# Who squares the residual stream behind the hybrid mixer and behind attention: GpSimd, or ScalarE and VectorE

## The chip, the core and the metric

One core of a Trainium2 chip runs the whole kernel as one program. The metric is device time in microseconds (us), the median of several executions. The engines run side by side, each with its own instruction queue, and meet only at semaphores: TensorE (PE in the profile, PEld for its weight loads), VectorE (DVE), ScalarE (ACT), GpSimd (POOL) and SyncE (SP), which here only issues transfers. On-chip data lie in SBUF (128 partitions), matmul results in PSUM.

## What is computed

A decoder trunk of two layers on 256 tokens of 1024 features, in float32. Shortened, the reference is:

```
for i in range(2):
    h = h + 0.5 * swiglu(rms_norm(h), gate, up, down)         # inner width 2816
    hn = rms_norm(h)
    h = h + (hybrid SSD/RG-LRU mixer(hn) if i == 0 else differential attention(hn)) @ w_out
    h = h + 0.5 * swiglu(rms_norm(h), gate, up, down)
return rms_norm(h)
```

rms_norm(h) = h * rsqrt(mean over the 1024 features of h*h + eps) * w. The sum of squares over the features, one number per token, is what the change is about.

## The kernel before

h is kept feature-major: 8 tiles h[:, d, :] of 128 features by 256 tokens. There are six phases, numbered n = 0 to 5: ffn, hybrid, ffn, ffn, attention, ffn; n = 6 stands for the final norm. Each phase ends with an output part that adds a product to the eight tiles of h one by one.

**Weights.** Every weight block (128 x 1024, or 128 x 1408 in a down projection) goes through a ring of four slots. SP loads it into `raw` once the slot's previous block has been split; ScalarE writes its rounded half `whi` (`split_hi`, L180) once TensorE has done with the block four earlier; VectorE writes the rest, `wlo` = raw - whi (`split_lo`, L185). TensorE multiplies whi with both halves of the activations and wlo with the high half: `multiply` (L196, L197, L200) in the mixers, `multiply_wide` (L212, L215) in the ffn phases. `convert_hi` and `convert_lo` do two blocks (a pair).

**Activations.** When a tile h[d] has been updated, ScalarE writes xn hi (`residual_hi`, L280: h times the norm weight, rounded) and VectorE xn lo (`residual_lo`, L289). The scale 1/rms is applied behind the first matmuls, so the next phase starts as soon as xn is there; its first matmuls wait for xn lo tile by tile. TensorE multiplies `sumsq` with a matrix of ones (`token_sums`, L337) after the first pair of the phase; `token_rms` (L347) and `token_scale` (L351) follow.

**Squares.** For n = 1 to 6 GpSimd does `residual_square` for every tile: at d = 0 sumsq = h*h (L313), else sq = h*h (L316) and sumsq = sumsq + sq (L320).

**Order.** Each engine's order is written out by hand. In the hybrid's output ScalarE does `convert_hi` of a pair and then `residual_hi` of one tile, d = 0 to 5; tiles 6 and 7 are handed to the next phase, which does tile 6, converts its first pair, does tile 7, converts its second pair. VectorE's `out_tile` waits for the product, adds it to h (`add_residual`, L357), does `convert_lo` of a pair, then `residual_lo`. In attention's output all goes by pairs of tiles: ScalarE converts a pair of blocks and does `residual_hi` twice; VectorE's `out_pair` does two `add_residual`, `convert_lo`, two `residual_lo`. `out_pair(0)` and `out_pair(1)` lie in attention; `out_pair(2)`, `convert_lo` of the ffn's first pair, `out_pair(3)`, and `convert_lo` of its second pair follow in the next phase. ScalarE has the same order: `residual_hi` 4 and 5, `convert_hi`, `residual_hi` 6 and 7, `convert_hi`, `token_rms`.

Of the kernel before, what the change touches and what calls it, by code (L numbers as in the profile page):

```python
# [22 lines left out]
DT, FT = D // P, FF // P  # L23
TC = T // P
F32, F32R, BF16 = mybir.dt.float32, mybir.dt.float32r, mybir.dt.bfloat16
ALU, ACT, AX = mybir.AluOpType, mybir.ActivationFunctionType, mybir.AxisListType.X
# [38 lines left out]
def norm_weight(phases, n):  # L65

    if n == len(phases):
        return VEC["final_norm"]
    kind, i = phases[n]
    if kind == "ffn":  # L70
        return VEC["norm_ff1" if i % 2 == 0 else "norm_ff2"] + DT * (i // 2)
    return VEC["norm_mix"] + DT * (0 if kind == "hyb" else 1)


def trunk(nc, a, out, phases=PHASES):
    ctx = ExitStack()
    with ctx:
        def sb(name, shape, dt=F32):
            return ctx.enter_context(nc.sbuf_tensor(name, shape, dt))

        def sem(name):
            return ctx.enter_context(nc.semaphore(name))
# [5 lines left out]
        h = sb("h", [P, DT, T])  # L88
# [3 lines left out]
        rms = sb("rms", [P, T])  # L92
        sq = sb("sq", [P, T])
        sumsq = sb("sumsq", [P, T])
# [31 lines left out]
        s_sq = sem("s_sq")  # L126
        s_acc = sem("s_acc")
# [4 lines left out]
        s_stat = sem("s_stat")  # L132
        s_rms = sem("s_rms")
        s_rb = sem("s_rb")
# [132 lines left out]
        def fresh(eng, n, d):  # L267

            if n == 0:
                eng.wait_ge(s_x[d // 2], 16)  # L270
            else:
                eng.wait_ge(s_h, DT * (n - 1) + d + 1)

        def residual_hi(act, n, d):
            fresh(act, n, d)
            w = norm_weight(phases, n) + d
            if n == len(phases):
                act.activation(fin[:, d, :], h[:, d, :], ACT.Copy, scale=vec[:, w:w + 1]).then_inc(s_fw, 1)
                return
            act.activation(xn[:, d, 0, :], h[:, d, :], ACT.Copy, scale=vec[:, w:w + 1]).then_inc(s_xhi, 1)  # L280

        def residual_lo(dve, n, d):
            if n == len(phases):
                return
            if n:
                dve.wait_ge(s_h, DT * (n - 1) + d + 1)
            dve.wait_ge(s_xhi, DT * n + d + 1)
            w = norm_weight(phases, n) + d
            dve.scalar_tensor_tensor(xn[:, d, 1, :], h[:, d, :], vec[:, w:w + 1],  # L289
                                     xn[:, d, 0, :].bitcast(F32), ALU.mult, ALU.subtract).then_inc(s_xlo, 1)  # L290

        xsq = arena[:, 4096:4096 + DT * T].rearrange("p (d t) -> p d t", d=DT)

# [11 lines left out]
        def squares_before(n):  # L305
            return n - 1

        def residual_square(pool, n, d):

            fresh(pool, n, d)  # L310
            if d == 0:
                pool.wait_ge(s_stat, n)
                pool.tensor_tensor(sumsq[:], h[:, d, :], h[:, d, :], ALU.mult).then_inc(s_acc, 1)  # L313
                return
            pool.wait_ge(s_acc, DT * squares_before(n) + d)
            pool.tensor_tensor(sq[:], h[:, d, :], h[:, d, :], ALU.mult).then_inc(s_sq, 1)  # L316
            if n == len(phases) and d == DT - 1:
                return
            pool.wait_ge(s_sq, (DT - 1) * squares_before(n) + d)
            pool.tensor_tensor(sumsq[:], sumsq[:], sq[:], ALU.add).then_inc(s_acc, 1)  # L320

        def sums_bank(n):
            wide_phase = n == len(phases) or phases[n][0] == "ffn"
            return banks[4 if wide_phase else 2][:, 0:T]
# [96 lines left out]
        def ffn_scalar(act, n, i, before):  # L421
# [18 lines left out]
            for g in range(2):  # L440
                before[g]()
                if p0 + g == 0:
                    for d in range(1, DT):
                        residual_hi(act, 0, d)
                    split_hi(act, 0, 0, DT, 0)
                    input_squares(act, 0)
                    split_hi(act, 1, 1, DT, 0)
                    for d in (2, 4, 6):
                        input_squares(act, d)
                else:  # L450
                    convert_hi(act, p0 + g, DT, n > 0)
# [9 lines left out]
            for e in range(DT):  # L461
                if e < 2:
                    corrections(p0 + FT - 2 + e, e)
                    silu(hb + FT - 2 + e, e)
                    hidden_hi(hb + FT - 2 + e, e, FT - 2 + e)
                else:
                    residual_hi(act, n + 1, e - 2)
                convert_hi(act, p0 + FT + e, KD)
            return [lambda: residual_hi(act, n + 1, DT - 2), lambda: residual_hi(act, n + 1, DT - 1)]

        def ffn_vector(dve, n, i, before):
# [33 lines left out]
            for g in range(2):  # L505
                before[g]()
                if p0 + g == 0:
                    for d in range(1, DT):
                        residual_lo(dve, 0, d)
                    split_lo(dve, 0, 0, DT)  # L510
                    split_lo(dve, 1, 1, DT)
                    input_sums(dve)
                else:
                    convert_lo(dve, p0 + g, DT)
# [19 lines left out]
        def down_out(dve, n, d):  # L534
            p = first[n] + FT + d
            dve.wait_ge(s_blk, 2 * p + 2)
            if n:
                dve.wait_ge(s_acc, DT * squares_before(n) + d + 1)
            acc = wide(0, d % 2)
            dve.scalar_tensor_tensor(h[:, d, :], acc[:, T:2 * T], 0.5, h[:, d, :], ALU.mult, ALU.add).then_inc(s_hr, 1)  # L540
            dve.wait_ge(s_hr, hidden_before(n) // FT * DT + d + 1)
            dve.scalar_tensor_tensor(h[:, d, :], acc[:, 0:T], 0.5, h[:, d, :], ALU.mult, ALU.add).then_inc(s_h, 1)  # L542
            residual_lo(dve, n + 1, d)
# [384 lines left out]
        def hyb_vector(dve, n, i, before):  # L928
# [231 lines left out]
            def out_tile(d, between=lambda: None):  # L1160
                p = p0 + 18 + d
                dve.wait_ge(s_blk, 2 * (p0 + 18) + OUT_BLOCKS.index((d, 1)) + 1)
                add_residual(dve, n, d, half(p, 0), 1.0)
                between()
                residual_lo(dve, n + 1, d)
# [537 lines left out]
        @block.gpsimd  # L1703
        def _(pool):
            for n in range(len(phases) + 1):
                for d in range(DT) if n else ():
                    residual_square(pool, n, d)
                if n == 0:
                    pool.wait_ge(s_gu, 4)
                    if any(kind == "hyb" for kind, _ in phases):  # L1710
                        hyb_weights(pool)
                    pool.dma_start(lamin, a["lam"]).then_inc(s_lamin, 16)
                if n < len(phases) and phases[n][0] != "ffn":
                    {"hyb": hyb_gpsimd, "att": att_gpsimd}[phases[n][0]](pool, n)
# [61 lines left out]
```

## Time and profile before

| | |
|---|---|
| median of 3 runs | 1093.44 us (1093.12 to 1094.49) |
| the profiled execution's own time | 1091.18 us |
| its span, first to last instruction | 1089.0 us |
| TensorE's granted clock over the span | 0.984 of full speed |
| busy: PE, DVE, ACT, POOL | 97%, 75%, 56%, 10% |
| hybrid's output and the start of phase 2 | about 355 to 402 us of the span |
| attention's output and the start of phase 5 | about 868 to 902 us |

All rows are of one execution. A time in front of a row is its start in us from the span's start; the second number is its length. "x2" says that two instructions that follow each other are shown in one row. In brackets stand the idle time of the engine ahead of the row and the instruction that ended it. Consecutive instructions of an engine overlap a little, so two VectorE instructions of 0.42 us start 0.34 us apart.

### The profile page before, as it was taken

To read this page: it belongs to the slowest core of one execution; us is meant where nothing else is said; L and a number is where in the kernel's file an instruction comes from. 1 tells how busy PE (TensorE), PEld (TensorE's weight loads), DVE (VectorE), ACT (ScalarE), POOL (GpSimd) and SP (SyncE) were. 2 spreads that over 40 slices of the span, in tenths; PEclk is the share of its full clock that TensorE was granted. 3 is DMA by queue.
4 is the path that set the end of the run, shared out by engine and by line. 5 is a ranking of instruction groups with operands and counts; after the bars stand their busy time and mean duration, and the time that the engine had idled before them with its cause. 6 is when DMAs were issued, how large, how long until landed. Compare 5 with 4: busy or idle time off the path is not lost.

```text
span 1089.0 us, 18413 instructions
## 1 busy us (share of the span) xinstructions
PE 1056.4 (97%) x6649; PEld 949.1 (87%) x6649; DVE 814.0 (75%) x1127; ACT 608.7 (56%) x964; POOL 104.4 (10%) x111
## 2 busy tenths in 40 slices
PE   9999999998998999999999999999999989999996
PEld 7888888897888998888888888888899988888885
DVE  6888765799889768887666888766599477888653
ACT  6555544666986445555535555544456746555442
POOL 0200012000131420000111000012000050000011
PEclk9999999998998999999999999999999999999998
DMA  9866676557433556667755666685465445666671
GB/s 254 215 193 193 184 218 177 149 144 210 118 110 107 173 169 192 193 191 209 204 160 157 192 192 192 185 222 164 121 166 161 116 137 173 193 192 200 191 188 39
DMA packets 365601, 189.07 MB, mean 174 GB/s; under 512 B 5840, under 2 KB 364512, under 8 KB 365552
## 3 DMA queue, kind: packets, MB, share of 16 engines
q1 hardware_dynamic: 365296, 187.84, 60.9%
q0 software_dynamic: 256, 0.59, 0.3%
q8 instruction: 29, 0.48, 0.2%
q14 instruction: 20, 0.16, 0.0%
HBM read 186.81 MB, written 1.06 MB: 173 GB/s over the span
## 4 chain that ended last, share of the span: by engine, by line
PE 85%; DVE 9%; ACT 4%; issue 2%; DMA 1%; SPq 0%; DVEq 0%; ACTq 0%
PE psum L212 44%; PE psum L215 23%; PE psum L196 5%; PE psum L200 5%; PE psum L197 4%; DVE wlo L185 3%; DVE arena L953 2%; DVE xn L289 1%; PE psum L1313 1%; ACT whi L180 1%; DMA raw<-in_ffn_gate 1%; DVE arena L941 0%; DVE arena L1037 0%; ACT xn L280 0%; DVE arena L1043 0%
## 5 line engine op out<-in xcount | busy, mean ns | idle before, releaser
L185 DVE TENSOR_TENSOR wlo<-raw,whi 128x1024 fp32r<-128x1024 f32 (+1 forms) x324 | 424.1, 1329 | 67.6 <-ACT whi L180 66.3
L180 ACT ACTIVATE whi<-raw 128x1024 fp32r<-128x1024 f32 (+1 forms) x322 | 351.7, 1113 | 28.5 <-PE psum L200 21.9
L212 PE MATMUL psum<-xn,whi 128*128 128x512 f32 x1408 | 356.1, 394 | 4.9 <-DVE xn L289 4.0
L212 PEld LDWEIGHTS psum<-xn,whi 128*128 128x128 f32 x1408 | 254.5, 190 | 52.6 <-DVE xn L289 5.6
L215 PEld LDWEIGHTS psum<-xn,wlo 128*128 128x128 f32 x1408 | 192.2, 190 | 13.7
L215 PE MATMUL psum<-xn,wlo 128*128 128x256 f32 x1408 | 196.4, 282 | 0.0
L212 PE MATMUL psum<-hid,whi 128*128 128x512 f32 x704 | 171.8, 391 | 0.0
L212 PEld LDWEIGHTS psum<-hid,whi 128*128 128x128 f32 x704 | 128.1, 189 | 24.0
L196 PE MATMUL psum<-xn,whi 128*128 128x256 f32 x480 | 125.2, 296 | 3.0 <-ACT arena L1453 2.2
L197 PE MATMUL psum<-xn,whi 128*128 128x256 f32 x480 | 122.2, 290 | 0.0
L196 PEld LDWEIGHTS psum<-xn,whi 128*128 128x128 f32 x480 | 95.3, 199 | 7.1 <-issue 3.1
L433 ACT ACTIVATE arena<-arena 128x256 f32<-128x256 f32 x88 | 36.9, 419 | 111.8 <-DVE arena L484 111.8
L215 PEld LDWEIGHTS psum<-hid,wlo 128*128 128x128 f32 x704 | 92.9, 191 | 4.9
L197 PEld LDWEIGHTS psum<-xn,whi 128*128 128x128 f32 x480 | 95.5, 199 | 0.2
L215 PE MATMUL psum<-hid,wlo 128*128 128x256 f32 x704 | 94.4, 282 | 0.0
L280 ACT ACTIVATE xn<-h,vec 128x256 fp32r<-128x256 f32 x48 | 23.3, 505 | 122.7 <-DVE h L542 101.4
L437 ACT ACTIVATE hid<-arena 128x256 fp32r<-128x256 f32 x88 | 36.8, 418 | 88.6 <-DVE arena L489 88.6
L494 DVE TENSOR_TENSOR hid<-arena,hid 128x256 f32 (+1 forms) x88 | 37.4, 425 | 59.8 <-ACT hid L437 59.8
L200 PE MATMUL psum<-xn,wlo 128*128 128x256 f32 x480 | 69.2, 288 | 0.0
L313 POOL TENSOR_TENSOR sumsq<-h 128x256 f32<-128x256 f32 x6 | 4.6, 765 | 626.1 <-DVE h L542 496.2
L200 PEld LDWEIGHTS psum<-xn,wlo 128*128 128x128 f32 x480 | 64.1, 198 | 0.0
L484 DVE TENSOR_TENSOR arena<-arena,rb 128x512 f32<-128x512 f32 x88 | 60.9, 692 | 3.1
(204 smaller groups left out, 991.4 us busy)
## 6 DMA issues: line engine op xcount, KB each, us to landing
raw<-in_ffn_gate SPq DMA_DIRECT2D x88, 512.0 KB, 3.8
raw<-in_ffn_up SPq DMA_DIRECT2D x88, 512.0 KB, 3.9
raw<-in_ffn_down SPq DMA_DIRECT2D x64, 704.0 KB, 4.8
raw<-in_hyb_w_in SPq DMA_DIRECT2D x36, 512.0 KB, 4.4
raw<-in_dif_w_qkv SPq DMA_DIRECT2D x24, 512.0 KB, 4.2
raw<-in_hyb_w_out SPq DMA_DIRECT2D x16, 512.0 KB, 4.4
raw<-in_dif_w_o SPq DMA_DIRECT2D x8, 512.0 KB, 4.1
hid<-cs_rows SPq DMA_DIRECT2D x4, 512.0 KB, 6.1
```

The lines of the kernel that those rows point to most:

```text
L180: act.activation(whi[:, s, 0:k * P], raw[:, s, 0:k * P], ACT.Copy).then_inc(s_whi, 1)
L185: dve.tensor_tensor(wlo[:, s, 0:k * P], raw[:, s, 0:k * P], whi[:, s, 0:k * P].bitcast(F32), ALU.subtract).then_inc(s_wlo, 1)
L196: pe.matmul(acc, hi[:, j, :], x[:, t, 0, :], start=start and j == 0, stop=False)
L197: pe.matmul(acc, hi[:, j, :], x[:, t, 1, :], start=False, stop=False)
L200: mm = pe.matmul(acc, lo[:, j, :], x[:, k0 + j, 0, :], start=False, stop=stop and j == k - 1)
L212: pe.matmul(acc, hi[:, j, :], x[:, t, :, :], start=start and j == 0, stop=False)
L215: mm = pe.matmul(acc[:, T:2 * T], lo[:, j, :], x[:, k0 + j, 0, :], start=False, stop=stop and j == k - 1)
L280: act.activation(xn[:, d, 0, :], h[:, d, :], ACT.Copy, scale=vec[:, w:w + 1]).then_inc(s_xhi, 1)
L433: act.activation(act_g[:, g, :], gu[:, g, 0, :], ACT.Silu).then_inc(s_silu, 1)
L437: act.activation(hid[:, bass.ds(j, 1), 0, :].rearrange("p a t -> p (a t)"), hu[:, g, :], ACT.Copy).then_inc(s_hhi, 1)
L484: dve.tensor_tensor(gu[:, g, :, :], gu[:, g, :, :], rb2, ALU.mult).then_inc(s_gn, 1)
L494: dve.tensor_tensor(v[:, 1, :], hu[:, g, :], v[:, 0, :].bitcast(F32), ALU.subtract).then_inc(s_hlo, 1)
```

## The change

For the phases behind the hybrid mixer and behind attention (n = 2 and n = 5) GpSimd does no squares. ScalarE squares each tile directly behind its xn hi, into `sumsq` at d = 0 and else into `sq` or `rms` in turn; VectorE adds the square to `sumsq` directly behind its xn lo. The other phases keep GpSimd.

```diff
@@ residual_hi
             act.activation(xn[:, d, 0, :], h[:, d, :], ACT.Copy, scale=vec[:, w:w + 1]).then_inc(s_xhi, 1)
+            scalar_square(act, n, d)
@@ residual_lo
             dve.scalar_tensor_tensor(xn[:, d, 1, :], h[:, d, :], vec[:, w:w + 1],
                                      xn[:, d, 0, :].bitcast(F32), ALU.mult, ALU.subtract).then_inc(s_xlo, 1)
+            vector_sum(dve, n, d)
@@
+        def by_scalar(n):
+            return 0 < n and phases[n - 1][0] != "ffn"
+        def sq_slot(d):
+            return (sq, rms)[d % 2][:]
         def residual_square(pool, n, d):
+            if by_scalar(n):
+                return
@@
+        def scalar_square(act, n, d):
+            if not by_scalar(n):
+                return
+            fresh(act, n, d)
+            if d == 0:
+                act.wait_ge(s_stat, n)
+                act.wait_ge(s_rb, n)
+                act.activation(sumsq[:], h[:, d, :], ACT.Square).then_inc(s_acc, 1)
+                return
+            act.wait_ge(s_acc, DT * squares_before(n) + max(d - 1, 1))
+            act.activation(sq_slot(d), h[:, d, :], ACT.Square).then_inc(s_sq, 1)
+        def vector_sum(dve, n, d):
+            if not by_scalar(n) or d == 0:
+                return
+            dve.wait_ge(s_acc, DT * squares_before(n) + d)
+            dve.wait_ge(s_sq, (DT - 1) * squares_before(n) + d)
+            dve.tensor_tensor(sumsq[:], sumsq[:], sq_slot(d), ALU.add).then_inc(s_acc, 1)
```

## Rows read from the trace of the kernel before

**Rows 1.** Waits of TensorE: engine, line, releaser: us in total, times, longest.

```profile
PE psum L196 <- DVE hid L1102: 2.0, 1, 2.0
PE psum L766 <- DVE small L1090: 1.6, 1, 1.6
...
PE psum L1366 <- DVE arena L1596: 1.0, 1, 1.0
```

**Rows 2.** Hybrid's output: length, PE, PEld, DVE, ACT, POOL busy, clock, DMA share, GB/s.

```profile
356.00:400.00 44.00, 43.97 (x353) 42.98 (x352) 30.02 (x32) 19.48 (x24) 20.29 (x15) 1.00 0.58 169
```

**Rows 3.** Timelines of PEld and ScalarE at the start of phase 2.

```profile
397.06 0.19 PEld L212 LDWEIGHTS psum<-xn,whi 128*128 128x128 f32 x1 [0.46 <-DVE xn L289]
398.34 1.28 ACT L347 ACT_TABLE_LOAD   x1
```

**Rows 4.** Timeline of TensorE, end of attention's output, start of phase 5.

```profile
887.78 1.63 PE L212 MATMUL psum<-xn,whi 128*128 128x512 f32 x6
892.55 0.50 PE L212 MATMUL psum<-xn,whi 128*128 128x512 f32 x1 [3.15 <-DVE xn L289]
893.43 0.50 PE L212 MATMUL psum<-xn,whi 128*128 128x512 f32 x1 [0.37 <-DVE xn L289]
...
894.78 3.52 PE L212 MATMUL psum<-xn,whi 128*128 128x512 f32 x8
```

**Rows 5.** Timeline of VectorE, attention's output.

```profile
874.99 0.76 DVE L357 SCALAR_TENSOR_TENSOR h<-psum,h 128x256 f32<-128x256 f32 x2 [2.83 <-PE psum L200]
875.66 3.08 DVE L185 TENSOR_TENSOR wlo<-raw,whi 128x1024 fp32r<-128x1024 f32 x2
...
879.95 0.74 DVE L357 SCALAR_TENSOR_TENSOR h<-psum,h 128x256 f32<-128x256 f32 x2
880.61 3.20 DVE L185 TENSOR_TENSOR wlo<-raw,whi 128x1024 fp32r<-128x1024 f32 x2
...
885.37 0.74 DVE L357 SCALAR_TENSOR_TENSOR h<-psum,h 128x256 f32<-128x256 f32 x2
886.44 1.36 DVE L289 SCALAR_TENSOR_TENSOR xn<-h,vec,xn 128x256 fp32r<-128x256 f32 x2 [0.33 <-ACT xn L280]
887.73 3.29 DVE L185 TENSOR_TENSOR wlo<-raw,whi 128x1024 fp32r<-128x1024 f32 x2
890.95 0.74 DVE L357 SCALAR_TENSOR_TENSOR h<-psum,h 128x256 f32<-128x256 f32 x2
892.01 1.36 DVE L289 SCALAR_TENSOR_TENSOR xn<-h,vec,xn 128x256 fp32r<-128x256 f32 x2 [0.32 <-ACT xn L280]
```

**Rows 6.** Timeline of VectorE, hybrid's output.

```profile
390.76 0.48 DVE L289 SCALAR_TENSOR_TENSOR xn<-h,vec,xn 128x256 fp32r<-128x256 f32 x1 [0.65 <-ACT xn L280]
391.64 2.42 DVE L185 TENSOR_TENSOR wlo<-raw,whi 128x1024 fp32r<-128x1024 f32 x2 [0.40 <-ACT whi L180]
```

**Rows 7.** Timeline of GpSimd, hybrid's output.

```profile
367.16 1.52 POOL L316 TENSOR_TENSOR sq<-h 128x256 f32<-128x256 f32 x1 [2.02 <-DVE h L357]
...
390.20 0.61 POOL L316 TENSOR_TENSOR sq<-h 128x256 f32<-128x256 f32 x1 [2.56 <-DVE h L357]
```

**Rows 8.** Stretch of attention's output, columns as in rows 2.

```profile
870.00:900.00 30.00, 26.48 (x187) 24.61 (x187) 21.70 (x25) 12.21 (x18) 15.62 (x15) 0.94 0.48 137
```

**Rows 9.** The page's costliest groups: busy, mean ns of one, idle before them.

```profile
L433 ACT ACTIVATE arena<-arena 128x256 f32<-128x256 f32 x88 | 36.9, 419 | 111.8 <-DVE arena L484 111.8
...
L494 DVE TENSOR_TENSOR hid<-arena,hid 128x256 f32 (+1 forms) x88 | 37.4, 425 | 59.8 <-ACT hid L437 59.8
```

**Rows 10.** Timeline of ScalarE, attention's output.

```profile
864.22 0.27 ACT L1475 ACTIVATE arena<-psum 128x128 f32<-128x128 f32 x1
...
885.82 0.91 ACT L280 ACTIVATE xn<-h,vec 128x256 fp32r<-128x256 f32 x2 [4.51 <-DVE h L357]
886.63 1.99 ACT L180 ACTIVATE whi<-raw 128x1024 fp32r<-128x1024 f32 x2
```

**Rows 11.** Stretch of 1 us behind the stall, columns as in rows 2.

```profile
895.00:896.00 1.00, 1.00 (x3) 0.77 (x3) 1.00 (x1) 0.00 (x0) 0.52 (x1) 0.50 0.04 13
```

## The prediction

> **What bounds the kernel now.** I read first the page's busy times, then the waits of TensorE, then the timelines of the two outputs that the change touches. TensorE is busy for 97% of the span by the page, so work taken from or given to another engine counts only where TensorE stands still for it. It waits inside the two mixers too, for instance 1.0, 1.6 and 2.0 us at three lines [rows 1]; the change does not touch those waits, but they tell of the clock below. Behind hybrid's output it hardly does. TensorE, ScalarE and VectorE are busy there for 43.97, 19.48 and 30.02 of 44 us [rows 2], and the only wait of phase 2's first matmuls is 0.46 us for xn lo of tile 7 [rows 3]. Behind attention's output it does: of phase 5's first eight matmuls six run, the seventh comes 3.15 us late, and the eighth loses another 0.37 [rows 4]. Both wait for VectorE's xn lo. So the place to cost is VectorE's queue from 874.99 to 893.4 us.
>
> What holds it up? The add to h at 890.95 follows the split of two blocks with no idle time in its row, and tile 6's product was there: the matmuls at 887.78 that follow it had begun. Its cycle from add to add was 4.96, 5.42 and 5.58 us [rows 5]. In it a pair of `wlo` takes 3.08 to 3.29 us and a pair of xn lo 1.36 [rows 5]. In hybrid's output the same pair of `wlo` takes 2.42 us at 391.64, where GpSimd is nearly done with that tile; xn lo alone is 0.48 [rows 6]. GpSimd's square is stretched too, to 1.52 us at 367.16 beside a `wlo`, from 0.61 at 390.20, where VectorE waits for ScalarE [rows 7]. So the two engines hold each other up, instruction by instruction, and GpSimd is busy for 15.62 of the 30 us at attention's output [rows 8].
>
> **What the change removes.** 30 GpSimd instructions, 15 in each output. In attention's output I take 2.42 us for a pair of `wlo` (2.34 from its start to the next instruction's) and 0.48 for an xn lo (0.40), the lengths without GpSimd [rows 6]. The adds to h stay as they are: a pair takes 0.74 to 0.76 us beside a busy GpSimd, which is two of 0.42 that overlap [rows 5]. The Trainium skill (GPSIMD Engine Reference, Key points) says that GpSimd shares its SBUF interfaces with VectorE and contends with instructions that have two SBUF inputs; the adds take one input from PSUM, so the trace agrees.
>
> **What it adds.** Eight squares to ScalarE and seven sums to VectorE in each output. No square of this shape stands in the trace; ScalarE's one-input work of 128x256 without a scale from memory is 0.42 us, VectorE's two-input work 0.425 [rows 9]. Behind another instruction they take some 0.35 and 0.34. A square might need its function table: in attention the squares at 864.22 [rows 10] run behind square roots, and no load stands in the timeline until 902.59, so none comes at n = 5. At n = 2 the table is that of the gelu; a load is 1.28 us [rows 3]. ScalarE has 24.5 of 44 us free there [rows 2], so even at one load the cost is nothing, and also 8 x 0.35 = 2.8 us of squares and 7 x 0.34 = 2.4 of sums lie beside TensorE's work. In that output the last xn hi waits for the last product, not for the squares: tile 6's square is some 5 us earlier. So I put the hybrid's side at 0; without that cover it could cost 0.35 us (a square ahead of tile 7's xn hi).
>
> **The waits.** Square d waits for sum d-2, behind which stand ScalarE's next xn hi and conversions; VectorE has issued that sum before it adds to tile d (hybrid) or in the pair before, so it is free. Sum d waits for square d; behind it stand the next xn lo and `wlo`. That one is on the path below. `token_sums` comes a whole pair of blocks behind the last sum, and no DMA is moved; SP's loads wait for `wlo`, which comes earlier.
>
> **The sum at attention's output**, from the first add at 874.99, whose product sets it:
> - first cycle: adds 0.67, `wlo` 2.34, two xn lo 0.80, one sum 0.34 = 4.15, so the next adds start at 879.14 (before 879.95)
> - second: 0.67 + 2.34 + 0.80 + 0.68 = 4.49, to 883.63 (before 885.37); tile 4's and 5's products must be there, and are: of the last four blocks, 24 matmuls at 0.12 us each, two follow them ahead of 887.78, so they end at 882.0
> - third, through ScalarE: 0.45 from add to xn hi (885.82 less 885.37), then xn hi, square, xn hi, square at 0.40 + 0.35 + 0.40 + 0.35 = 1.50, the first conversion 1.05 (1.99 for two that overlap) [rows 10], 0.11 to VectorE, `wlo` 2.34 = 5.45, to 889.08. Before it was 890.95: 1.87 earlier. Tile 7's product ends at about 887.9, so it does not hold the adds.
> - tail: xn lo of tile 7 ended 2.42 behind the adds (893.37). Now xn hi 6 at +0.45, the square, xn hi 7 at +1.20 to 1.71, xn lo 7 from 1.82 to 2.30: 0.12 less.
>
> Together TensorE's eighth matmul comes 2.0 us earlier, at about 891.4. Bounds: the shares of GpSimd in the five pairs on the path are (3.08 + 3.20 + 3.29 - 3 x 2.34) plus about 1.5 for the xn lo, some 4 us; the new instructions take back 2. A square at 0.51 (as xn hi) or sums with a wait of 0.1 each would cost 0.3 to 0.7 more; the gain is between 1.3 and 2.2.
>
> **The clock.** Right behind that stall the granted clock is 0.50, that is 1.2 GHz [rows 11], and eight matmuls of 512 columns take 3.52 us [rows 4]; at the pace of the six at 887.78 they would take 2.1. With the narrow ones around them this costs about 1.5 us. TensorE had stood still for 3.15 + 0.37 us. The other falls in the windows of 1 us of attention and hybrid follow stalls of 2.0 us or more, and one a stall of 1.6 with matmuls of one column behind it; one of 1.0 us has none [rows 1]. New stalls here: 889.4 to 890.7 and 890.9 to 891.4, together 1.8 us with a matmul between. That is just under the nearest rows, with dense work on both sides. I take it that the clock stays at 2.4 GHz; 1.5 us more are gained, 3.5 in all. The Trainium skill (TensorE: Matmul & The Clock Gate, part 1) says that the matmul at which the clock changes differs from run to run of one kernel; no row of a single execution can show it, and by it the stall of 1.8 us falls in some runs and not in others, between -2.0 and -3.5. That is a reason to widen, not to move, the number.
>
> **The rivals.**
> - *The clock falls all the same.* For it: the 1.6 us stall before a fall. Only the stall's 2.0 us is gained: 1091.4.
> - *The stall is held by something else.* If tile 7's path is relieved but a square, its wait or a conversion keeps VectorE as late, 0.5 us is left: 1092.9. For it: in the third cycle ScalarE, with 1.50 us of four instructions ahead of the conversion, sets the end, and VectorE idles some 0.5 us.
> - *VectorE's length is not GpSimd's doing* but that of ScalarE or the transfers beside it. Then `wlo` stays at 3.2, five sums come ahead of the last adds (1.7 us), and sum 6 and square 6 come ahead of xn lo 7 (0.8): 2.5 us slower, 1095.9. It decides once less than 2 of the 4 us go. Against it: GpSimd's own instructions stretch at the same moments, and in hybrid's output the pair shortens when GpSimd is done, with ScalarE and transfers as before.
>
> **How the numbers follow.** The profiled execution took 1091.18 us with a span of 1089.0, 2.3 us below the median of the runs; the sum gives a span of 1085.5, and against the median 1093.44 - 3.5 = 1089.9. Chances: clock stays 0.50, clock falls 0.27, little left 0.15, slower 0.08. A change within 0.2% (2.2 us) is about what this measurement can't tell from none. The first case is faster; of the second about a third; the third is the same: faster 0.58, same 0.34, slower 0.08. The range takes in the first three with their spreads (a gain of 2.2 with 2.3 by the clock, if more than the one slow stretch goes, for the first): 1088.9 to 1093.6; the likeliest case alone is 1089.0 to 1090.8.
>
> **What would show it.** After: no GpSimd work between 340 and 400 or 870 and 900 us; `wlo` pairs of 2.4 and xn lo of 0.48 in attention's output; adds near 879.1, 883.6, 889.1; a wait of TensorE for xn lo of about 1.3 + 0.5 us; granted clock 1.00 behind it; hybrid's output unchanged in length, with at most one table load more. I am wrong if `wlo` stays above 3 us, if squares take over 0.5, or if phase 2's first matmuls wait over 0.5 us.

## The result and the profile after

The changed kernel took 1087.2 us, the median of 5 executions from 1086.41 to 1088.16; the kernel before 1093.12 us (5, from 1091.16 to 1094.49). The ratio is 0.9944, its 95% interval 0.9932 to 0.9956: faster by 0.56%, between 4.8 and 7.4 us. Forecast were 1089.9 and a range from 1088.9. Timed again, the same kernel had a median of 1089.1 (below), so part of the miss is spread; part is not.

VectorE's timeline at attention's output, changed kernel (line numbers are 1 to 32 higher from L280 on: L389 is the add to h, L290 xn lo, L352 the sum), answers to [rows 5]:

```profile
874.58 0.76 DVE L389 SCALAR_TENSOR_TENSOR h<-psum,h 128x256 f32<-128x256 f32 x2 [2.83 <-PE psum L200]
875.25 2.35 DVE L185 TENSOR_TENSOR wlo<-raw,whi 128x1024 fp32r<-128x1024 f32 x2
877.51 0.88 DVE L290 SCALAR_TENSOR_TENSOR xn<-h,vec,xn 128x256 fp32r<-128x256 f32 x2
878.31 0.42 DVE L352 TENSOR_TENSOR sumsq<-sumsq,rms 128x256 f32<-128x256 f32 x1
878.64 0.75 DVE L389 SCALAR_TENSOR_TENSOR h<-psum,h 128x256 f32<-128x256 f32 x2
...
883.04 0.75 DVE L389 SCALAR_TENSOR_TENSOR h<-psum,h 128x256 f32<-128x256 f32 x2
884.12 0.48 DVE L290 SCALAR_TENSOR_TENSOR xn<-h,vec,xn 128x256 fp32r<-128x256 f32 x1 [0.33 <-ACT xn L280]
...
886.00 2.36 DVE L185 TENSOR_TENSOR wlo<-raw,whi 128x1024 fp32r<-128x1024 f32 x2 [0.33 <-ACT whi L180]
888.28 0.75 DVE L389 SCALAR_TENSOR_TENSOR h<-psum,h 128x256 f32<-128x256 f32 x2
```

The cycles from add to add are now 4.06, 4.40 and 5.24 us, where they were 4.96, 5.42 and 5.58. A pair of `wlo` is 2.35 instead of 3.08 to 3.29, a pair of xn lo 0.88 instead of 1.36. In the third cycle VectorE waits for ScalarE's conversion: 0.33 us at 886.00. ScalarE's part of that cycle:

```profile
883.50 0.51 ACT L280 ACTIVATE xn<-h,vec 128x256 fp32r<-128x256 f32 x1 [2.88 <-DVE h L389]
883.91 0.40 ACT L344 ACTIVATE sq<-h 128x256 f32<-128x256 f32 x1
884.22 0.49 ACT L280 ACTIVATE xn<-h,vec 128x256 fp32r<-128x256 f32 x1
884.62 0.40 ACT L344 ACTIVATE rms<-h 128x256 f32<-128x256 f32 x1
884.92 1.99 ACT L180 ACTIVATE whi<-raw 128x1024 fp32r<-128x1024 f32 x2
```

TensorE at the start of phase 5, which answers to [rows 4]:

```profile
887.34 1.55 PE L212 MATMUL psum<-xn,whi 128*128 128x512 f32 x6
889.89 0.50 PE L212 MATMUL psum<-xn,whi 128*128 128x512 f32 x1 [1.00 <-DVE xn L290]
890.62 0.50 PE L212 MATMUL psum<-xn,whi 128*128 128x512 f32 x1 [0.23 <-DVE xn L290]
...
891.90 2.00 PE L212 MATMUL psum<-xn,whi 128*128 128x512 f32 x8
...
894.94 2.20 PE L212 MATMUL psum<-xn,whi 128*128 128x512 f32 x8
```

The stall of 3.15 + 0.37 us is 1.00 + 0.23, and the eight matmuls behind it, 3.52 us long before, take 2.00: the clock did not fall. The last row is the first matmul behind `token_sums`; it comes 7.60 us behind the six matmuls, where before (887.78 to 899.33) it was 11.55.

The two outputs as stretches, answering to [rows 2] and [rows 8]:

```profile
356.00:400.00 44.00, 43.97 (x351) 42.94 (x351) 27.33 (x39) 22.27 (x32) 0.00 (x0) 1.00 0.60 171
870.00:900.00 30.00, 28.77 (x208) 26.74 (x206) 22.37 (x36) 18.44 (x30) 0.00 (x0) 1.00 0.49 141
```

In hybrid's output VectorE works 2.7 us less although it has the sums too, and TensorE is as busy as before. VectorE's add there still waits for TensorE, and tile 7's xn lo still takes 0.48 us behind ScalarE's xn hi:

```profile
383.16 0.42 DVE L389 SCALAR_TENSOR_TENSOR h<-psum,h 128x256 f32<-128x256 f32 x1 [2.33 <-PE psum L200]
...
395.75 0.48 DVE L290 SCALAR_TENSOR_TENSOR xn<-h,vec,xn 128x256 fp32r<-128x256 f32 x1 [0.65 <-ACT xn L280]
```

No function table was loaded for the squares: ScalarE's timeline has none between 341 and 397.87 us, where the one for the square root stands as before, and none at attention's output before 898.20.

### The profile page after: what moved, and what is told of

Its sections match the earlier page's. It is cut to its first block and busy times, and to the rows that moved or that the text cites. A ratio compares the mean times of both kernels' runs of the same rounds, so it can differ in the third digit from the quotient of the medians.

```text
span 1084.6 us, 18427 instructions
## 1 busy us (share of the span) xinstructions
PE 1053.5 (97%) x6649; PEld 946.5 (87%) x6649; DVE 808.5 (75%) x1141; ACT 613.2 (57%) x980; POOL 68.5 (6%) x81
## 5 line engine op out<-in xcount | busy, mean ns | idle before, releaser
L185 DVE TENSOR_TENSOR wlo<-raw,whi 128x1024 fp32r<-128x1024 f32 (+1 forms) x324 | 418.3, 1311 | 68.7 <-ACT whi L180 67.1
L280 ACT ACTIVATE xn<-h,vec 128x256 fp32r<-128x256 f32 x48 | 23.6, 504 | 117.2 <-DVE h L574 101.4
L512 DVE TENSOR_TENSOR arena<-psum,arena 128x512 f32<-128x512 f32 x88 | 60.2, 684 | 3.2 <-ACT arena L460 3.2
```

Of the source, the lines that this page charges most:

```text
L185: dve.tensor_tensor(wlo[:, s, 0:k * P], raw[:, s, 0:k * P], whi[:, s, 0:k * P].bitcast(F32), ALU.subtract).then_inc(s_wlo, 1)
L512: dve.tensor_tensor(gu[:, g, :, :], wide_parts(g)[0], cor[:, g, :, :], ALU.add).then_inc(s_gu, 1)
```

## Experiments

Differences in us with an interval are the ratio and its interval, less one, times 1093.4.

### Which output brings the gain, and how far does the kernel before vary

The kernel before, run again unchanged:

> The kernel before, unchanged, timed like the others, to see how much of the 5.9 us is the spread of its own executions. Theory A (the path behind attention gains 4.0 us in the two profiles, and the rest is that the profiled execution of before was a fast one): median within 0.7 us of 1093.1, spans from 1089 to 1092.5, granted clock from 0.981 to 0.985, the faster ones at the higher clock. Rival B (hybrid's output or a later phase gains too, unseen): spans of before all near 1089 to 1090.

1092.13 us (12 executions, 1091.18 to 1095.7), ratio to before 0.9997 (0.9986 to 1.0009). So one unchanged kernel moves over 4.5 us from execution to execution, and the profiled ones (spans 1089.0 and 1089.2) lie at its fast end. That is more than theory A allowed: the median is 1.0 us below 1093.1 and the spans reach 1093.5. The time goes with TensorE's granted clock: the eight executions up to 1093.2 us have 0.984 to 0.987 over their span, the four from 1093.85 us on 0.980 or 0.981. The intervals below, for 5 to 7 executions of the changed kernel and its variants, reach 1.3 to 1.8 us to either side.

```diff
-            return 0 < n and phases[n - 1][0] != "ffn"
+            return 0 < n and phases[n - 1][0] == "att"
```

> The change in attention's output alone; hybrid's squares stay with GpSimd. Theory A (all of the gain is at attention's output): 1087.2 within 0.7 us. Rival B (the hybrid's side has the 1.9 us that the two profiles do not show): 1089 or more.

1088.56 us (5), ratio 0.9953 (0.9939 to 0.9967). Its own number falls between the two expectations, but it is the same as the changed kernel's within both intervals, and its profile has the same stall of 1.00 + 0.23 us, with the same cycles from add to add (4.07, 4.40 and 5.23 us). What makes that profiled execution the slowest of the five, 1090.12 us, lies ahead of this output: its first add comes at 878.24 us, in the changed kernel's profile at 874.58.

```diff
-            return 0 < n and phases[n - 1][0] != "ffn"
+            return 0 < n and phases[n - 1][0] == "hyb"
```

> The change in hybrid's output alone. Theory A: no difference to before, within 0.7 us; the first eight matmuls of phase 2 wait 0.3 to 0.5 us for xn lo as before. Rival B: 1.5 to 2 us faster.

1093.51 us (12), ratio 1.0005 (0.9995 to 1.0015): nothing. In its profile the weight load of phase 2's eighth matmul waits 0.46 us for xn lo, as before. Rival B falls. All of the gain is at attention's output.

### What the stall costs by the clock

```diff
+            def need_x(t):
+                if n == 5 and t == 6:
+                    for _ in range(10):
+                        pe.matmul(banks[5], hid[:, 0, 0, 0:P], hid[:, 0, :, :], start=True, stop=True)
+                pe.wait_ge(s_xlo, DT * n + t + 1)
-            gate_up(p0, 0, lambda t: pe.wait_ge(s_xlo, DT * n + t + 1), lambda: read_out(pe, p0 - 1))
+            gate_up(p0, 0, need_x, lambda: read_out(pe, p0 - 1))
```

> The kernel before with ten matmuls of 512 columns more (some 2.3 us at full clock, into a PSUM bank that nobody reads) between the sixth and the seventh matmul of phase 5, inside the stall of 3.15 us, so that TensorE does not stand still for long there. The stall's end stays where it is. If the fall of the clock costs what the profile shows, 1.5 us are gained, and the 1 us stretches behind the stall show 1.00. If in typical executions the stall costs more clock than in the profiled one, the gain is 2.5 to 3.5 us. If the clock has nothing to do with the stall: no gain.

1090.4 us (12), ratio 0.9973 (0.9964 to 0.9981), so 3.0 us (2.1 to 3.9) are gained by matmuls whose result nobody reads: more than the 1.5 us of the one profile, and the second of the three cases that were expected. The mean granted clock of these 12 executions is 0.987, and 0.983 in the 29 of the kernel before that were timed with them. TensorE's timeline of this kernel:

```profile
888.69 1.61 PE L212 MATMUL psum<-xn,whi 128*128 128x512 f32 x6
890.14 2.43 PE L410 MATMUL psum<-hid 128*128 128x512 f32 x10
893.50 0.50 PE L212 MATMUL psum<-xn,whi 128*128 128x512 f32 x1 [0.93 <-DVE xn L289]
894.37 0.50 PE L212 MATMUL psum<-xn,whi 128*128 128x512 f32 x1 [0.37 <-DVE xn L289]
```

The seventh matmul comes 4.81 us behind the six, as before (4.77); only the idle time is filled. The clock shows 1.00 in every stretch of 1 us behind it, and the first matmul behind `token_sums` comes at 10.01 us instead of 11.55. From there to the changed kernel's 7.60 it is 2.41 us, the shorter stall itself.

The timed gain was above what one profile showed. So two more profiles of the kernel before were taken:

> One more profile of the kernel before, for what the clock costs behind the stall. From the start of phase 5's first six matmuls to the first matmul behind token_sums it took 11.55, 12.23 and 11.52 us in the three profiles with that stall, and 10.01 with the stall filled. Theory A: again between 11.5 and 12.5. Rival: some executions lose over 2.5 us there (over 12.5), which would be the rest between the profiles' 1.5 to 2.2 and the 2.9 us of the timed comparison.

> As the look before it: between 11.5 and 12.5 us by theory A, over 12.5 by the rival.

It was 12.38 and 11.33 us, the second a little below what was expected. The five profiles with this stall have 11.33, 11.52, 11.55, 12.23 and 12.38, a mean of 11.80, so the fall costs 1.3 to 2.4 us, 1.8 in the mean. Its start moves. In the first of the two:

```profile
890.00:891.00 1.00, 0.00 (x0) 0.00 (x0) 0.67 (x3) 0.69 (x2) 0.61 (x1) 0.91 1.01 296
891.00:892.00 1.00, 0.53 (x1) 0.29 (x1) 1.00 (x2) 1.00 (x2) 0.96 (x1) 0.50 0.85 241
...
896.00:897.00 1.00, 1.00 (x4) 0.81 (x3) 0.00 (x0) 0.00 (x0) 0.00 (x0) 0.50 1.10 332
897.00:898.00 1.00, 1.00 (x5) 0.76 (x5) 0.00 (x0) 0.00 (x0) 0.00 (x0) 0.68 0.64 176
```

Here the clock is low from the stall's last microsecond to 897.7, nearly seven microseconds. In the profile that the prediction rests on it fell only at 894.6, behind the stall, and was back at 898. No profile lost over 2.5 us, so what the timed comparison has above 2.4 us is not explained by them; its interval reaches down to 2.1. None of the five is an execution at 0.980 or 0.981 either (they have 0.982 to 0.988), so what the fall costs in those is not shown.

### Is the rest real

> The changed kernel, unchanged, timed again. Its five executions so far had a median of 1087.2, while the change in attention's output alone had 1088.6, and the two profiles show 4.0 to 4.6 us gained between the first add of attention's output and the scale of phase 5. Theory A (what is above that is spread of the executions): now 1087.5 to 1089, 4.5 to 5.5 us below before. Rival (the last 1 to 2 us are real and come from somewhere else): 1087.2 again or less, 6 us below.

1089.08 us (6, 1087.76 to 1090.12), ratio 0.9959 (0.9942 to 0.9975). The first median was on the fast side; 1087.5 to 1089 had been expected, and this is 0.1 above. Both series together are 11 executions with a median of 1088.1, some 5 us below before.

The two profiles of the changed kernel (1086.41 and 1088.79 us) show where its own executions differ. The cycles at attention's output are the same to 0.02 us, and the way from the six matmuls to the first one behind `token_sums` is 7.60 and 7.61 us. But the first add of that output comes at 874.58 us in one and at 876.95 in the other: all of the 2.4 us is lost ahead of it. Part of it is clock. In both TensorE waits 2.15 us near 781 us, at the start of attention, which the change does not touch; in the first profile the granted clock is back at 1.00 at 786, in the second it is low from 781.3 to 788.1. The same stretch in the two, in this order (columns as in [rows 2]):

```profile
786.00:787.00 1.00, 1.00 (x11) 1.00 (x10) 0.36 (x1) 0.00 (x0) 0.00 (x0) 1.00 1.14 341
786.00:787.00 1.00, 1.00 (x6) 1.00 (x6) 0.79 (x2) 0.00 (x0) 0.00 (x0) 0.50 0.26 75
```

```diff
         def residual_square(pool, n, d):
+            if n == 5:
+                fresh(pool, n, d)
...
+                pool.tensor_tensor(xsq[:, min(d, 1), :], h[:, d, :], h[:, d, :], ALU.mult).then_inc(s_scr, 1)
...
+                    pool.tensor_tensor(xsq[:, 0, :], xsq[:, 0, :], xsq[:, 1, :], ALU.add).then_inc(s_scr, 1)
+                return
             if by_scalar(n):
```

(xsq is a part of the arena that is free there. Left out here: the waits between the two, the test that tile 0 has no sum, and a wait before h is written again.)

> The changed kernel, but GpSimd does the 15 squares and sums at attention's output as well, into scratch that nobody reads, so that its work stands beside ScalarE's and VectorE's. If GpSimd's instructions are what stretches VectorE's: pairs of wlo of 3.0 us or more again, xn lo of 0.8 or more, the first matmul with tile 6 more than 3.5 us late, the clock at 0.50 behind it, and 1093 to 1096 us. If they are not: 1087 to 1089.

1095.81 us (12), ratio 1.0021 (1.0012 to 1.0031). With GpSimd's 15 instructions beside them, VectorE's are long again, the new sums too:

```profile
877.98 3.08 DVE L186 TENSOR_TENSOR wlo<-raw,whi 128x1024 fp32r<-128x1024 f32 x2
880.99 1.35 DVE L291 SCALAR_TENSOR_TENSOR xn<-h,vec,xn 128x256 fp32r<-128x256 f32 x2
882.27 0.41 DVE L362 TENSOR_TENSOR sumsq<-sumsq,rms 128x256 f32<-128x256 f32 x1
882.60 0.74 DVE L399 SCALAR_TENSOR_TENSOR h<-psum,h 128x256 f32<-128x256 f32 x2
883.26 3.20 DVE L186 TENSOR_TENSOR wlo<-raw,whi 128x1024 fp32r<-128x1024 f32 x2
886.39 0.83 DVE L291 SCALAR_TENSOR_TENSOR xn<-h,vec,xn 128x256 fp32r<-128x256 f32 x1
887.14 0.95 DVE L362 TENSOR_TENSOR sumsq<-sumsq,sq 128x256 f32<-128x256 f32 x1
...
892.73 2.35 DVE L186 TENSOR_TENSOR wlo<-raw,whi 128x1024 fp32r<-128x1024 f32 x2
```

and two of GpSimd's beside them:

```profile
885.53 1.41 POOL L324 TENSOR_TENSOR arena<-h 128x256 f32<-128x256 f32 x1
887.02 0.80 POOL L327 TENSOR_TENSOR arena<-arena 128x256 f32<-128x256 f32 x1
```

3.08 and 3.20 are the very numbers of [rows 5], and 1.35 stands beside 1.36. At 892.73 GpSimd is idle, and the pair takes 2.35. The rows fit one waiting for the whole of the other's instruction: GpSimd's square ends at 886.94, 0.48 us behind the pair of `wlo` (886.46); xn lo ends 0.28 us behind that square; the sum ends 0.27 us behind GpSimd's sum (887.82). TensorE's stall is 3.21 + 1.12 us, behind 1.54 us ahead of the six matmuls, and the clock falls. This is the kernel that the third rival of the prediction had in mind (the squares moved, VectorE still slow), and its time is that rival's 1095.9. The way from the first add to the last is 1.73 us longer than before and the tail to the eighth matmul 0.76, where the rival had 1.7 and 0.8. That both fit so closely is in part luck: the third pair of `wlo` is short again, and the small instructions ahead of it are longer than the rival had them. Against the changed kernel only GpSimd's work was added. So it is GpSimd's instructions, and neither ScalarE nor the transfers, that stretch VectorE's.

### What is left of the stall

```diff
+        def late_squares(act, a, b):
+            act.wait_ge(s_h, DT * 4 + b)
+            act.activation(xsq[:, a:b, :], h[:, a:b, :], ACT.Square).then_inc(s_q5, 1)
+        def late_sum(dve, k):
+            dve.wait_ge(s_q5, min(k + 1, 3))
...
+            if k < 3:
+                dve.tensor_tensor(xsq[:, 0:2, :], xsq[:, 0:2, :], xsq[:, 2 * k + 2:2 * k + 4, :],
+                                  ALU.add).then_inc(s_a5, 1)
+            else:
+                dve.tensor_tensor(sumsq[:], xsq[:, 0, :], xsq[:, 1, :], ALU.add).then_inc(s_a5, 1)
...
         def residual_square(pool, n, d):
+            if n == 5:
+                return
...
@@ ScalarE, attention
+            late_squares(act, 0, 4)
-                    lambda: [residual_hi(act, n + 1, d) for d in (6, 7)]]
+                    lambda: [late_squares(act, 4, 6)] + [residual_hi(act, n + 1, d) for d in (6, 7)]
+                    + [late_squares(act, 6, 8)]]
@@ VectorE, attention
-            return [lambda: out_pair(2), lambda: out_pair(3)]
+            return [lambda: [out_pair(2), late_sum(dve, 0)],
+                    lambda: [out_pair(3)] + [late_sum(dve, k) for k in (1, 2, 3)]]
```

(Left out here: the wait of each sum for the one before, and the waits of `token_sums` and of the next adds to h, which now count these sums.)

> The kernel before, with attention's squares by ScalarE in three wide instructions where it stands idle (tiles 0 to 3 behind xn hi 3, tiles 4 and 5 behind the next conversion, 6 and 7 behind xn hi 7) and VectorE's sums in four instructions, one behind xn lo 5 and three behind xn lo 7. GpSimd does none there. The last adds then start at 0.7 us less than in the changed kernel, held by TensorE's last product at about +13.0 us from the first add instead of VectorE (+13.7), and xn lo 7 needs 0.35 less. Expected: the stall of 1.0 + 0.2 us goes nearly wholly, 0.8 to 1.1 us faster than the changed kernel, so 1086.5 to 1088. If the sums, now behind xn lo 7, make token_sums wait, the gain is given back.

1086.83 us (6, 1085.68 to 1089.35), ratio to before 0.9943 (0.9926 to 0.9959). The last adds now wait for TensorE's product, and no longer for VectorE's own queue:

```profile
884.84 2.35 DVE L187 TENSOR_TENSOR wlo<-raw,whi 128x1024 fp32r<-128x1024 f32 x2
887.86 0.76 DVE L378 SCALAR_TENSOR_TENSOR h<-psum,h 128x256 f32<-128x256 f32 x2 [0.67 <-PE psum L202]
888.94 0.88 DVE L291 SCALAR_TENSOR_TENSOR xn<-h,vec,xn 128x256 fp32r<-128x256 f32 x2 [0.33 <-ACT xn L282]
889.74 1.48 DVE L319 TENSOR_TENSOR arena<-arena 128x512 f32<-128x512 f32 x2
```

and TensorE's stall is 0.27 us:

```profile
887.66 1.55 PE L214 MATMUL psum<-xn,whi 128*128 128x512 f32 x6
889.48 0.90 PE L214 MATMUL psum<-xn,whi 128*128 128x512 f32 x2 [0.27 <-DVE xn L291]
```

The first matmul behind `token_sums` comes at 894.21, that is 6.55 us behind the six instead of 7.60: 1.05 us, as expected. The timed medians differ by 2.2 from the changed kernel's in the same comparison, with intervals that overlap, so the profile's microsecond is the better number. This version is ahead of the kernel before by 4.5 to 8.1 us; over the changed kernel its gain is shown by the trace alone.

```diff
+                if n == 5 and t == 6:
+                    for _ in range(4):
+                        pe.matmul(banks[5], hid[:, 0, 0, 0:P], hid[:, 0, :, :], start=True, stop=True)
```

> The changed kernel with four matmuls of 512 columns more (0.9 us, nobody reads them) between the sixth and the seventh of phase 5, in its stall of 1.0 us. If the clock does not fall there any more in any execution, nothing changes: within 0.7 us of the changed kernel. If it falls in some, this is 0.5 to 1.5 us faster in the median.

1088.99 us (7), ratio 0.9962 (0.9948 to 0.9976), within 0.1 us of the changed kernel in the same comparison. The four profiles with the stall of 1.00 + 0.23 us, or with it filled, show 1.00 behind it. So no clock is seen to be left to gain there, within intervals of 1.5 to 1.8 us.

## Why the prediction was right in kind and short in size

- **Where the time lies.** Right. Hybrid's output is worth 0 (its own experiment), attention's all of it.
- **GpSimd and VectorE hold each other up.** Right, and shown by adding GpSimd's work back: the time of the rival that denied it, 1095.9, was met to 0.1 us by the kernel that restores the hold-up. One of its supports is weaker than it was put. The adds to h do not run beside a busy GpSimd for the whole pair: its square starts at 885.86 in the pair from 885.37 to 886.11, so that only the second add has it beside. That one is 0.41 us long in all four pairs, which is enough for what was concluded.
- **The cycles.** Forecast 4.15, 4.49 and 5.45 us, measured 4.06, 4.40 and 5.24; the tail from the last adds to the eighth matmul 2.34 as forecast (2.30 and the start). From the first add to the eighth matmul that is 16.04 us, where 16.4 were forecast and 18.44 were before. Mis-sized are three terms: a pair of `wlo` is 2.35 and not 2.42, which the row at 391.64 had because GpSimd's sum still ran into its start, to 391.85 (taken three times); a square is 0.40, so that the next instruction starts 0.31 behind it and not 0.35; and from the first conversion's start VectorE's `wlo` comes 1.08 us later and not 1.16 (the 0.11 us to VectorE had no row). Path: 2.4 us gained instead of 2.0. That is outside the upper bound of 2.2 that the text gave to this term: it names things that could cost more, and none that could cost less.
- **The clock.** That it would stay up was right, and the stall was even shorter (1.23 us in all, not 1.8). The size, 1.5 us, was read from one execution, and right for it. Five have 1.3 to 2.4, and the timed filler says 3.0 (2.1 to 3.9). The two dearest are those where the clock was low from within the stall until past 897 us. In five profiles of one stall the clock fell inside it or up to 1.2 us behind it, and the loss differed by 1.1 us. The nearest row of the comparison moves as well: the stall of 2.0 us near 348 us [rows 1] has a clock of 0.50 behind it in the profile of before, and 1.00 when the kernel before was profiled again and in the changed kernel's. The prediction used the cited rule of the Trainium skill (TensorE: Matmul & The Clock Gate, part 1), that the matmul at which the clock changes differs between runs of one kernel, only for the new stall. The page states it of the rise at a kernel's start; these falls agree with it.
- **The sum: what failed.** The mechanism held; two terms of the sum were too small. The path was put at 2.0 us, 2.2 at most, and is 2.4; the clock was put at 1.5, 2.3 at most, and is 3.0 by the timed filler (2.1 to 3.9), 1.3 to 2.4 in profiles. 2.4 + 3.0 = 5.4 us is what the 11 executions of both series show together (some 5 us), where the forecast had 3.5 and the low end of its range, 1088.9, allowed 4.5. The rest of the first result's 5.9 us is spread: 1087.2 lies outside the range, the second series' 1089.1 inside it, and the range had nothing for executions of one kernel that differ by 4.5 us. The median of three that it was counted from was not at fault: 29 executions of the kernel before, timed with the first experiments, have 1093.31. What stays open is why the filler gains more than the profiles' 1.8 us in the mean.
- **The rival on the squares' side** (ScalarE holds the third cycle) was half right: ScalarE does set it, with 0.33 us of idle VectorE, but the gain stayed. Moving the squares off that place and the sums behind xn lo 7 takes 1.05 us more.

## What to carry to other kernels

Before costing a move away from GpSimd, look at what VectorE's two-input instructions take with GpSimd idle and with it busy; here 4.3 us of relief on the path (2.5 on three pairs of `wlo`, 1.8 on three of xn lo, from start to start) stand against 1.9 us of new work and waits on it, and 2.4 are left. A stall of TensorE has two prices, its length and the clock behind it; read the second from several executions, because it moves. Work that nobody waits for soon (here sums that are needed some 4 us later) belongs behind the last instruction that TensorE waits for, and not between those.

## What was not expected of the hardware

The hold-up goes both ways and, by the rows above, by whole instructions. At attention's output xn lo took 0.48 us, or 0.83 to 0.96 beside a GpSimd instruction, a sum 0.42 or 0.95, GpSimd's square 0.61 or 1.41 (1.52 in hybrid's). VectorE's adds with one input from PSUM took 0.41 us beside GpSimd's square too. And ten useless matmuls of 2.4 us, put into a stall, made the kernel 0.27% faster.
